# TensorE takes three modulation chunks ahead of T; the output matrix in two early slots; states copied by rows

## The diff under test

TensorE takes the modulation chunks 2, 3 and 4 before it waits for T; chunk 5 follows the products with T. ScalarE makes one copy of states (`lay_states(0)`) in place of three before it issues the loads of T, and the states are copied into SC chunk by chunk, in rows of 192 values. The stationary operand of the state products is then 32 chunks of one stream, with four products of 32 columns where two of 64 stood. The matrix w_out goes to ring slots 1 and 2, loaded as soon as their last modulation units are used. The homes of the first experts' units move accordingly, as do some small buffers.

```diff
@@ -178,7 +178,7 @@
             return nc.alloc_sbuf_tensor_at(name, shape, dt, offset=off)
 
         ring = [at(f"ring{i}", RING + i * SLOT, [P, 4, D]) for i in range(NSLOT)]
-        HOME = ((0, 1, 2, 3, 4, 5), (7, 9, 10, 6, 8, 11))
+        HOME = ((0, 9, 10, 3, 4, 5), (7, 8, 1, 2, 6, 11))
         spare = at("spare", D_OFF, [P, 4, D])
 
         gm = at("gm", A_OFF, [P, 2, G, CH, HS])
@@ -195,15 +195,13 @@
         Zg = at("Zg", B_OFF + 13824, [P, 3, CH, 8 * HS])
         zT = at("zT", A_OFF, [P, NCT, 256])
         GT = at("GT", C_OFF, [P, 2, NP, P])
-        SC = at("SC", C_OFF, [P, 2, 2, NP, 2 * NC])
-        rb = at("rb", C_OFF, [P, 3, D])
+        SC = at("SC", C_OFF, [P, NC, 2, 2 * G])
+        rb = at("rb", RING + 6 * SLOT, [P, 3, D])
+        h_mid = at("h_mid", RING + 6 * SLOT + 12288, [P, D])
         bb = at("bb", W_OFF, [P, 2, G, 3, HS])
         wglu = at("wglu", W_OFF, [P, NCT, DS5])
-        sqj = at("sqj", RING + 8 * SLOT, [P, D])
-        otmp = at("otmp", RING + 8 * SLOT + 4096, [P, HALF])
-        h_mid = at("h_mid", RING + 8 * SLOT + 6144, [P, D])
         ca = at("ca", D_OFF, [P, 2, 5, G, HS])
-        wout = at("wout", D_OFF, [P, KD, D])
+        wout = at("wout", RING + SLOT, [P, KD, D])
         U = at("U", U_OFF, [P, NP, TC])
         scan_p = at("scan_p", U_OFF + 6144, [P, 2, 2 * G])
 
@@ -226,6 +224,7 @@
         CO = F_OFF + 8192 + 6144
         cst = at("cst", CO, [P, CW])
         CB = CO + _C["triu"][0] * 4
+        otmp = at("otmp", CO + _C["ccbd"][0] * 4, [P, HALF])
         selT = at("selT", CB, [P, 2 * P])
         Xs = at("Xs", CB + 1024, [P, QU])
         XT = at("XT", CB + 2048, [P, 2, P])
@@ -423,26 +422,28 @@
             load(wglu[:, :, :].rearrange("p k c -> p (k c)"), w_glu, "wglu_in")
             sp.wait_ge(sem("kd_out"), 16 * 6)
             load(braw[:, :, :].rearrange("p n d -> p (n d)"), biases, "braw_in")
+            for i in (1, 2):
+                sp.wait_ge(early_used[i], seen[i])
+            load(wout[:, :, :].rearrange("p k c -> p (k c)"), w_out, "wout_in")
 
             def prefetch(e, i):
                 sp.dma_start(slot(e, i), half_of(W6[i][0][0, e], i)).then_inc(unit_in[e][i], 16)
 
-            for i in (1, 2, 0):
-                sp.wait_ge(early_used[i], seen[i])
-                prefetch(0, i)
-
+            sp.wait_ge(early_used[0], seen[0])
+            prefetch(0, 0)
             sp.wait_ge(sem("mod_rows"), 6)
             for s in range(2):
                 load(mods_dram[s].rearrange("j (q i) -> q j i", q=4),
                      mod[s:P:32, 2 * MODW:6 * MODW].rearrange("q (j i) -> q j i", j=4), "mods_out")
             sp.wait_ge(bank_full, first["y"] + 3)
-            load(wout[:, :, :].rearrange("p k c -> p (k c)"), w_out, "wout_in")
+            prefetch(0, 1)
             sp.wait_ge(sem("mods_out"), 16 * 2)
             for b in range(4):
                 load(rb[32 * b:32 * b + 32, :, :].rearrange("p n d -> p (n d)"),
                      mods_dram[b % 2:b % 2 + 1, 0:3, :].rearrange("s j d -> s (j d)").broadcast_to([32, 3 * D]), "rb_in")
             load(wrt[:, :, :].rearrange("p k e -> p (k e)"), w_router, "route_in")
             load(brt[:, :], b_router, "route_in")
+            prefetch(0, 2)
             sp.wait_ge(sem("bias_ready"), 1)
             sp.wait_ge(bank_full, first["zT"] + 3)
             prefetch(0, 4)
@@ -450,15 +451,15 @@
             sp.wait_ge(sem("yc_ready"), 3)
             prefetch(0, 3)
             prefetch(1, 0)
+            prefetch(1, 1)
             sp.wait_ge(bank_full, first["o"] + 4)
-            for i in (1, 2):
-                prefetch(1, i)
+            prefetch(1, 2)
+            prefetch(1, 3)
             for tau in range(2):
                 sp.wait_ge(sem("x2_ready"), 2 * tau + 2)
                 load(x_dram[:, tau * D:(tau + 1) * D], x_tok[:, tau, :], "kept")
             sp.wait_ge(sem("h2_ready"), 4)
-            for i in (3, 4):
-                prefetch(1, i)
+            prefetch(1, 4)
             sp.wait_ge(sem("kept"), 16 * 2)
             sp.wait_ge(bank_full, first["lg"] + 1)
             prefetch(1, 5)
@@ -679,7 +680,8 @@
                     pe.matmul(o, Zs[:, s, t, 0:P], C("cosL"), start=True, stop=False)
                     ins = pe.matmul(o, Zs[:, s, t, P:2 * P], C("sinL"), start=False, stop=True)
             full(ins)
-            mod_chunk(2)
+            for j in range(2, 5):
+                mod_chunk(j)
 
             pe.wait_ge(sem("T_in"), 16 * 8)
             for kb in range(3):
@@ -690,8 +692,7 @@
                         rows = slice(64 * g2, 64 * g2 + 64)
                         pe.matmul(b[rows, kk * 64:(kk + 1) * 64], U[rows, k, :], T[rows, :, k, :],
                                   start=(kk == 0), stop=False, skip_group_check=True)
-            for j in range(3, 6):
-                mod_chunk(j)
+            mod_chunk(5)
 
             pe.wait_ge(sem("states_laid"), NC // 2)
             for kb in range(3):
@@ -699,10 +700,10 @@
                 for kk in range(8):
                     k = 8 * kb + kk
                     for r in range(2):
-                        for g2 in range(2):
-                            g = 2 * k + g2
-                            ins = pe.matmul(b[64 * g2:64 * g2 + 64, kk * 64:(kk + 1) * 64],
-                                            SC[:, r, g2, k, :], ca[:, r, 1:5, g, :],
+                        for x in range(4):
+                            g2, st = x // 2, x % 2
+                            ins = pe.matmul(b[32 * x:32 * x + 32, kk * 64:(kk + 1) * 64],
+                                            SC[:, :, r, g2 * G + 2 * k + st], ca[:, r, 1:5, 2 * k + g2, :],
                                             start=False, stop=(r == 1), skip_group_check=True)
                 full(ins)
             pe.wait_ge(sem("state"), NC)
@@ -990,8 +991,8 @@
                 act.wait_ge(sem("state"), t + 3)
                 for rows, chunks in ((slice(0, 64), slice(t, t + 4)),
                                      (slice(64, 128), slice(NC - 1 - t, NC - 5 - t if t < NC - 4 else None, -1))):
-                    act.copy(SC[rows, :, :, :, :].rearrange("p r g k (s c) -> p (r g k s) c", c=NC)[:, :, chunks],
-                             SL[rows, t:t + 4, :, :].rearrange("p t r x -> p (r x) t")).then_inc(sem("states_laid"), 1)
+                    act.copy(SC[rows, chunks, :, :].rearrange("p c r x -> p c (r x)"),
+                             SL[rows, t:t + 4, :, :].rearrange("p c r x -> p c (r x)")).then_inc(sem("states_laid"), 1)
 
             def windows_out(g2, x, slots, lags):
                 r0 = 64 * g2 + 16 * x
@@ -1007,15 +1008,14 @@
                 windows_out(g2, 2, slice(0, 1), slice(3, 4))
             b = filled(act, "yf")
             copy_signal(ycT[:, NCT:KD, :], b.rearrange("p (t x) -> p t x", x=256), "yf", 0, "yf_ready")
-            for t in (0, 4, 8):
-                lay_states(t)
+            lay_states(0)
             act.wait_ge(sem("kd_out"), 16 * 6)
             for g2 in range(2):
                 for jj in range(CH):
                     r0 = 64 * g2 + 16 * jj
                     act.dma_start(T[r0:r0 + 16, :, :, :].rearrange("p i k h -> p (i k h)"),
                                   kd_dram[g2, :, (3 - jj) * lag:(7 - jj) * lag]).then_inc(sem("T_in"), 16)
-            for t in range(12, NC, 4):
+            for t in range(4, NC, 4):
                 lay_states(t)
 
             for kb in range(3):
@@ -1046,7 +1046,7 @@
 
             for tau in range(2):
                 act.wait_ge(sem("x2_ready"), 2 * tau + 2)
-                act.activation(sqj[:, :], x_tok[:, tau, :], ACT.Square, scale=D ** -0.5, accum_out=ss[:, tau:tau + 1])\
+                act.activation(h2[:, tau, :], x_tok[:, tau, :], ACT.Square, scale=D ** -0.5, accum_out=ss[:, tau:tau + 1])\
                     .then_inc(sem("ss_ready"), 1)
                 act.wait_ge(sem("ss_ready"), 3 + tau)
                 act.activation(ss[:, 4 + tau:5 + tau], ss[:, tau:tau + 1], ACT.Sqrt, bias=EPS).then_inc(sem("rms_ready"), 1)
```

## What the kernel has to compute

```python
mod = silu(cond) @ w_ada + b_ada                 # six rows of 1024 per stream: shift1, scale1, gate1, shift2, scale2, gate2
h = rms_norm(x, norm1_g) * (1 + scale1) + shift1
proj = h @ w_in                                  # 768 columns to the S5 mixer, 256 to the Fourier mixer
s[l] = abar * s[l-1] + bu[l]                     # two directions, 48 groups, 64 complex states
y = d_skip * u + Re(C @ s)
z = gelu(y); y_s5 = z * sigmoid(z @ w_glu)
x = x + gate1 * (concat([y_s5, y_f]) @ w_out)
h2 = rms_norm(x, norm2_g) * (1 + scale2) + shift2
logits = h2 @ w_router + b_router                # top 4 of 32 experts
x = x + gate2 * sum_e comb[e] * (clamped_swiglu(h2 @ w_gate[e] + b_gate[e], h2 @ w_up[e] + b_up[e]) @ w_down[e] + b_down[e])
out = rms_norm(x, norm_f_g)
```

## Where the time went without the edit

| | |
|---|---|
| median of 3 runs | 1170.23 us (1169.51 to 1172.03) |
| profiled execution, its own time | 1172.35 us |
| its span | 1170.5 us |
| PE busy, matmuls | 942.2 us (80%) |
| DVE busy | 343.7 us (29%) |
| ACT busy | 229.3 us (20%) |
| moved by DMA | 451.92 MB, mean 386 GB/s |
| mean granted TensorE clock | 0.916 |

### Profiler output for the unedited kernel

One profiled execution on the slowest core, in us unless ns is written; L12 is line 12 of the kernel. 1 busy time (PEld: TensorE's weight loads), 2 busy tenths in 40 slices (PEclk: granted clock), 3 DMA queues, 4 the chain that ended last, 5 costly groups with the idle time before them and its releaser, 6 DMA issues.

```text
span 1170.5 us, 32540 instructions
## 1 busy us (share of the span) xinstructions
PE 942.2 (80%) x14078; PEld 563.0 (48%) x14079; DVE 343.7 (29%) x827; ACT 229.3 (20%) x376; POOL 8.0 (1%) x10
## 2 busy tenths in 40 slices
PE   3798467869999886999686978999976999787864
PEld 1467245445566453555353535555533555343431
DVE  8778623332222221122111111222211222121213
ACT  4252811111111111111111111111100111011111
POOL 2000000000000000000000000000000000000000
PEclk8799778959999998999998989999988999899996
DMA  9605699789999999999999999999999999999996
GB/s 379 286 1 192 232 389 338 302 335 421 427 426 426 426 425 427 426 427 426 426 426 426 427 427 426 426 426 426 427 426 427 426 426 427 426 427 426 426 426 207
DMA packets 41602, 451.92 MB, mean 386 GB/s; under 512 B 4315, under 2 KB 4667, under 8 KB 6155
## 3 DMA queue, kind: packets, MB, share of 16 engines
q1 hardware_dynamic: 40698, 449.89, 92.6%
q10 hardware_dynamic: 880, 1.71, 0.7%
HBM read 449.05 MB, written 2.52 MB: 386 GB/s over the span
## 4 chain that ended last, share of the span: by engine, by line
PE 46%; DMA 38%; DVE 7%; SPq 4%; issue 2%; ACT 1%; ACTq 1%; POOL 0%; DVEq 0%; PEldq 0%; POOLq 0%
DMA ring<-in_w_down 32%; PE ps L834 19%; PE ps L865 11%; SPq L483 3%; DMA wout<-in_w_out 3%; PE ps L739 3%; PE ps L767 3%; PE ps L531 2%; DMA spare<-in_w_ada 2%; PE ps L609 2%; DMA ring<-in_w_ada 1%; DVE acts L1409 1%; DVE upc L1405 1%; DVE actT L1413 1%; DVE upc L1402 1%
## 5 line engine op out<-in xcount | busy, mean ns | idle before, releaser
L834 PE MATMUL ps<-ring,XT 128*32 128x256 f32 x6528 | 400.5, 397 | 69.6 <-DMA ring<-in_w_gate 36.4
L834 PEld LDWEIGHTS ps<-ring,XT 128*32 128x32 f32 x6528 | 217.4, 114 | 218.7 <-DMA ring<-in_w_gate 44.2
L865 PE MATMUL ps<-ring,actT 128*32 128x256 f32 x3264 | 197.8, 393 | 32.8 <-DMA ring<-in_w_down 30.0
L865 PEld LDWEIGHTS ps<-ring,actT 128*32 128x32 f32 x3264 | 102.5, 112 | 113.7 <-DMA ring<-in_w_down 34.1
L1400 DVE TENSOR_SCALAR gcl<-ps 128x256 f32<-128x256 f32 x51 | 21.7, 425 | 273.0 <-PE ps L834 273.0
L1402 DVE TENSOR_SCALAR upc<-ps 128x256 f32<-128x256 f32 x51 | 21.6, 425 | 253.2 <-PE ps L834 253.2
L1073 ACT COPY selT<-ps 128x256 f32<-128x256 f32 x51 | 19.0, 372 | 332.9 <-PE ps L531 332.9
L1070 ACT ACT_TABLE_LOAD x51 | 65.4, 1283 | 7.7 <-DVEq L1363 2.3
L810 PE MATMUL ps<-ys,selT 32*128 32x256 f32 x832 | 63.2, 420 | 0.5 <-ACT ys L1075 0.5
L1070 ACT ACTIVATE sgm<-gcl 128x256 f32<-128x256 f32 x51 | 21.3, 417 | 203.5 <-DVE gcl L1400 203.5
L1075 ACT COPY ys<-ps 128x256 f32<-128x256 f32 x51 | 19.0, 372 | 213.1 <-PE ps L865 213.1
(11 more groups left out here) (234 smaller groups left out, 703.1 us busy)
## 6 DMA issues: line engine op xcount, KB each, us to landing
ring<-in_w_gate SPq DMA_DIRECT2D x64, 2048.0 KB, 30.1
ring<-in_w_up SPq DMA_DIRECT2D x64, 2048.0 KB, 35.1
ring<-in_w_down SPq DMA_DIRECT2D x64, 2048.0 KB, 38.8
ring<-in_w_ada SPq DMA_DIRECT2D x11, 2048.0 KB, 12.4
ring<-in_w_in SPq DMA_DIRECT2D x2, 2048.0 KB, 19.4
wout<-in_w_out SPq DMA_DIRECT2D x1, 4096.0 KB, 30.6
wglu<-in_w_glu SPq DMA_DIRECT2D x1, 2304.0 KB, 21.6
spare<-in_w_ada SPq DMA_DIRECT2D x1, 2048.0 KB, 23.5
```

The costliest lines, as they stand in the source:

```text
L834: ins = pe.matmul(out[32 * fq:32 * fq + 32, :], XT[:, k % 2, (k // 2) * 32:(k // 2) * 32 + 32], w(i)[:, k % 4, fq * QU:(fq + 1) * QU], sta ...
L865: ins = pe.matmul(pY[32 * dq:32 * dq + 32, :], actT[:, k % 2, (k // 2) * 32:(k // 2) * 32 + 32], w(i)[:, k % 4, dq * QU:(dq + 1) * QU], st ...
```

## Measured

Run time stayed within half a per cent, down by 0.49%.

| | before | after |
|---|---|---|
| median of 16 runs each | 1172.03 us (1167.74 to 1174.78) | 1166.38 us (1161.54 to 1170.37) |
| ratio | | 0.9951, 95% interval 0.9937 to 0.9964 |
| span of the profiled execution | 1170.5 us | 1164.1 us (its own time 1165.91 us) |
| mean rate of DMA in 114 to 264 us | 320 GB/s | 340 GB/s |
| ACT busy | 229.3 us | 218.0 us |

The change made the kernel faster by 0.49%, 5.7 us between the medians. The forecast was 15 us.

A forecast was written before the change was run, and what follows sets the result against it. The prediction took the kernel to be bound by DMA from the first expert rounds on. Its terms, 13 us for order, minus 3 for state products, plus 5 for w_out, gave 15 us: 1155 us, range 1148 to 1162 us.

The forecast's parts named there:

- the bound: From the first expert rounds on DMA binds, so the time changes by as much as the first round starts earlier.
- DMA's own work: Loads up to the first round end near 235 us, ahead of a first round near 242 us, giving back little.
- the cost of the state products: Twice as many products with half the columns cost nothing to 6 us more than 5.91 us; 3 us taken.
- the two gains: Before the first expert round: chunks 3 and 4 ahead of T gain 13 us; w_out loaded early gains 5 us.
- The wait for w_out: The projection's 6.58 us wait goes: w_out lands near 165 us, projection starts near 181.5 us instead of 196.93 us.
- The stretches behind it: To the w_glu product's end some 24 us, projection 30.01 us, then 30 us to the first round: all unchanged.
- The way to slower that was named: Narrow state products take over twice as long, T comes late, w_glu starts later: 1175 us; chance of slower 0.03.

## Review

### Why the prediction was wrong

**The direction and the bound were right.** The forecast said that the kernel is bound by DMA from the first expert round on, so that time changes by as much as the first round starts earlier. What DMA has moved by then is the closer measure. The mean rates of DMA in 114 to 264 us bear this out. It was 320 GB/s before, 340 after, 361 in the changed kernel with the old layout and products of the states put back, 320 in the kernel before with the new ones put in. At the 426 GB/s of the later stretches, 20 GB/s over 150 us are 3.0 MB or 7.0 us, and 41 GB/s are 14.4 us; the spans are 6.4 us and 15.4 us shorter (1164.1 and 1155.1 us against 1170.5 us). With the new states alone the rate and the time stayed (span 1170.0 us), though the first round started 2.1 us earlier; with the change but for the new states, it started 15.3 us earlier.

The forecast also had DMA's own work done near 235 us, so that it would give back little. DMA ran at full rate until 244 us in the changed kernel and until 241 us with the old states put back.

**The step that failed is the cost of the state products.** The forecast took 3 us more for them, from a range of nothing to 6 us, and so 9 us in all. They took 19.3 us instead of 5.9 us, 13.4 us more. Their own execution is only 3.3 us of that: the four bursts sum to 1.59 + 2.66 + 3.65 + 1.31 = 9.2 us, about what was forecast. The other 10.05 us are pauses of 1.21, 6.56 and 2.28 us, in which TensorE waits for its own program code. No row of the profile says so in words ("issue" names nothing); four findings do. Twice the products are twice the instructions, 192 matmul and 192 weight load records more, and the instruction queue carried 19 packets (0.31 MB, 16 KB each) instead of 17 (0.28 MB). The bursts between two pauses hold 128 records of each kind, 256 instructions, and one such packet lies 1.9 to 3.0 us ahead of each burst that follows a pause. With the bulk loads held back, the same products took 9.2 us, with pauses of 0.45 and 0.82 us; in the changed kernel the DMA engines, which carry the packets too, were at full share. And with the old wide products split into as many instructions as the new ones, a pause of 5.57 us came, so it isn't the narrow products that make it.

The section "Instruction fetch mechanics" of the Trainium skill's page "Runtime: NRT & Kernel Launch" says that an engine's code is refilled in blocks of 16 KiB, 256 instructions, through a DMA queue of its own. The bursts of 128 and 128 records agree. It also calls the cost of crossing such a boundary "mostly hidden"; here the measurement decides otherwise, as a crossing cost up to 6.56 us with DMA saturated, and 0.45 and 0.82 us with DMA quiet.

**This is the main cause of the missed gain.** With the old layout, copies and products of the states put back in the changed kernel it took 1156.17 us instead of 1166.38 us. So order and w_out give some 15 to 16 us, and the states by rows take 9 to 10 us of them away. That 1156.17 us lies near the forecast of 1155 us is luck: without the new states the forecast's own terms give 13 + 5 = 18 us, or 1152 us. Of some 9 us that are missing from the forecast, 6 to 7 us are the states (9 to 10 us in place of 3) and 2 to 3 us the two gains (15 to 16 us in place of 18). A copy of states got shorter, 830 ns instead of 1548 ns for 64x768 elements, but TensorE wasn't waiting for it.

**The states cost nothing where they had slack.** In the kernel before, the same new states stretched the products to 16.8 us and left the time at 1172.34 us. TensorE had waited 6.58 us for w_out there, and w_out landed at 196.4 us instead of 196.9 us; the w_glu product, the transposes ahead of it and the projection also ran shorter, so that the projection started only 0.7 us later and ended 1.6 us earlier. With w_out early (landed at 170.7 us, issued at 149.7 us, 21.0 us) there is no such wait left to hide the products. The parts of this change don't add up for that reason: by itself the new copy costs 0.0%, after the two others it costs some 0.8%.

**The two gains were sized wrong, in opposite directions.** The forecast gave 13 us to the order and 5 us to the early w_out. With the order alone put into the kernel before it took 1164.67 us, a ratio of 0.9944 or 6.6 us; with all of the change but the order and the new states, a ratio of 0.9933 or 7.8 us. Part of the first is seen at chunk 5: it ended at 151.3 us, not at 147 us, 4.3 us short of the forecast and 8.9 us earlier than before. The loads did run on, but T now shares the queues with them: its loads took 12.7 us in the median and 18.7 us at most instead of 6.5 us, and DMA moved 290 and 255 GB/s in 126 to 138 us although its share was 1.03 and 0.98. Why the rate was so low at full share isn't shown. The halves of the chunks took 3.64 us at a clock of 0.50, where those just after other work took 1.93 us.

**The wait for w_out went as forecast,** though w_out landed at 170.7 us, not near 165 us: the w_glu product, which ended at 190.4 us, hid that. The stretches behind it were a little shorter than forecast. The w_glu product ended 19.7 us after the state products instead of 24 us; the projection took 27.70 us instead of 30.01 us, at full clock from its start and without a wait ahead of it; from its end to the first round it was 30 us as before. These gave back some 7 us of the 14.7 us by which the state products ended late (170.7 us where 156 us was forecast), so that the first round came at 249.4 us and not at 242 us.

**The way to slower that was named was partly met:** the narrow products took over twice as long and T came late, at 142.9 us. But the reason given for the first, the narrow stationaries, was not the one. The range of 1148 to 1162 us ended 4.4 us below the median of 1166.38 us because it left no room for pauses that come with the number of instructions while DMA is full.

### What to carry to other kernels

Count instructions as a cost of their own where DMA is saturated: a long run of short matmuls passes through 256 instructions in a few microseconds, and each next block of code has to queue with the bulk loads. Before splitting products for a cheaper copy, look whether anyone waits for the copy, and look in the trace for pauses with "issue" between bursts of the same length. A part that costs nothing by itself can cost nine or ten microseconds once another part has taken away its slack, so each part is to be timed both alone and with the rest.

### What the runs showed of the hardware

- A block of TensorE's code that arrives late stops it without a semaphore: pauses of 6.56 and 2.28 us around a burst of exactly 128 matmul and 128 weight load records. At all eight such pauses in four kernels TensorE went on 1.9 to 3.0 us after a packet was on the DMA engines, with bulk loads beside it or not (packet in 157.5 to 158 us, on at 160.26 us with the loads held; packet in 160.5 to 161 us, on at 163.51 us in the changed kernel).
- A load can land at the same time although it is issued later: with the new states put into the kernel before, the load of w_out was issued 10.1 us later and landed 0.5 us earlier, with DMA at a share of 1.01 all the while in both kernels.
- TensorE's granted clock in the changed kernel was 1.00 (2.4 GHz) in 154.3 to 157 us and 0.50 (1.2 GHz) in 163.5 to 167.2 us, after the pause of 6.56 us; the two bursts of 128 records on either side of it took 2.66 us and 3.65 us. So a pause costs its own length and then something more.
